# A hybrid decoder step on one core: first loads reordered, router operands swapped, last eviction in front of sums

## What was changed

- SP's first loads: the identity alone (the first 128 columns of the constants), x tile 0, `wq` in two halves with a semaphore each, x tile 1, `wkv`, the rest of the constants, x tiles 2 to 4. PE turns x tile 0, projects it with `wq` half by half (`first_queries`), turns x tile 1, and projects with `wkv`; x tile t+2 is turned behind `qkv(t)`. For all tiles but the first, ACT empties both halves of `xT`. POOL clears `qbd` later, before the pages of sequence 2.
- `keysT(0)` goes from behind the dots to a place in front of `rt(4)`, on PE and on ACT.
- `stnat` gets a place of its own and is issued behind the stores of k, ki and v.
- The router: w_router is the stationary operand (64 columns) and h moves, 512 columns at once (`rT`, 0) and 64 for the sample (`rT`, 1). Even and odd steps go to the two halves of the output partitions. ACT copies the result to `logitT`, and one product with a constant of two stacked identities (`stack`) adds the halves and turns them to token rows. `ROUTER_ORDER` follows.
- The `further` branch keeps its weights in the ring's slots, and the last two preloads come in front of it.
- In the last two rounds DVE adds units 0 to 3 and 4 instead of 0 to 4 and 5 to 7. Units 5 to 9 follow the last `y_half`.

```diff
-ROUTER_ORDER = [("hT", 0), ("hT", 1), ("hT", 2), ("hT", 3), ("r", 0), ("r", 1), ("hT", 4), ("r", 2), ("r", 3), ("r", 4)]
+ROUTER_ORDER = [("hT", 0), ("hT", 1), ("hT", 2), ("hT", 3), ("rT", 0), ("hT", 4), ("rT", 1), ("r", 0), ("r", 1), ("r", 2), ("r", 3), ("r", 4)]
...
-        stnat = at(PV + 28416, 512, DB * PST)
+        stnat = at(GATE + 36 * KB, 512, DB * PST)
...
+        ov_w13 = ring[0].rearrange("p (k n) -> p k n", k=KT)
+        ov_w2_rows = ring[1][:, 2 * D:4 * D]
...
         def _(sp):
-            sp.dma_start(cst, a["consts"]).then_inc(consts_in, 16)
-            for t in range(4):
-                sp.dma_start(xs[:, t, :], xp[:, t, :]).then_inc(x_in[t], 16)
-            sp.dma_start(xs[0:NS, 4, :], xsm).then_inc(x_in[4], 16)
+            sp.dma_start(ident, a["consts"][:, 0:P]).then_inc(ident_in, 16)
+            def load_x(t):
+                sp.dma_start(xs[0:ROWS[t], t, :], xp[:, t, :] if t < 4 else xsm).then_inc(x_in[t], 16)
+            load_x(0)
...
-            load_ring("wq")
+            sp.dma_start(ring_view("wq")[:, 0:KT // 2, :], RING_ITEMS[0][1][:, 0:KT // 2, :]).then_inc(wq_begun, 16)
+            sp.dma_start(ring_view("wq")[:, KT // 2:, :], RING_ITEMS[0][1][:, KT // 2:, :]).then_inc(ring_in[0], 16)
+            load_x(1)
             load_ring("wkv")
+            sp.dma_start(at(C0 + 4 * P, NCONST - P), a["consts"][:, P:NCONST]).then_inc(consts_in, 16)
+            for t in range(2, NT):
+                load_x(t)
...
             sp.wait_ge(h_stored, 16 * NT)
+            load_13(3, 3)
+            load_2(0, 0)
+            filled(sp, ("s13", NT - 1))
...
             sp.wait_ge(ov_done, rounds + 1)
-            load_13(3, 3)
-            load_2(0, 0)
...
-            filled(pool, ("xT", NT - 1, 0))
-            filled(pool, ("xT", NT - 1, 1))
-            nc.gpsimd.memset(qbd, 0.0).then_inc(blocks_cleared, 1)
             for t in range(NT):
+                if t == 2:
+                    filled(pool, ("xT", NT - 1, 0))
+                    filled(pool, ("xT", NT - 1, 1))
+                    nc.gpsimd.memset(qbd, 0.0).then_inc(blocks_cleared, 1)
                 if t in (2, 4):
                     some_keys(t // 2 + 1)
...
+            pool.dma_start(stnat, a["state_pool"][0].rearrange("b s n -> (b s) n")).then_inc(aux_in, 16)
             pool.dma_start(v_new, o["v_sample"][0].rearrange("b t d -> t b d")).then_inc(vnew_in, 16)
...
-            filled(pool, ("sc", 1, 4))
-            pool.dma_start(stnat, a["state_pool"][0].rearrange("b s n -> (b s) n")).then_inc(aux_in, 16)
...
+            def first_queries():
+                w = ring_view("wq")
+                b = claim(pe, ("q", 0))
+                for k in range(KT):
+                    if k == 0:
+                        pe.wait_ge(wq_begun, 16)
+                    if k == KT // 2:
+                        weights(pe, "wq")
+                    ins = mm(b[:, :], xT[:, k, span(0)], w[:, k, :], start=(k == 0), stop=(k == KT - 1))
+                fills(ins, ("q", 0))
...
             for t in range(1, NT):
                 qkv(t)
                 rt(t - 1)
+            keysT(0)
             rt(NT - 1)
...
-                read(pe, ("hT", t, 1))
+                if kind == "rT":
+                    read(pe, ("hT", (3, 4)[t], 1))
+                    c0, n = ((0, SEQ), (SEQ, NS))[t]
+                    b = claim(pe, ("rT", t))
+                    for k in range(0, KT, 2):
+                        for odd in range(2):
+                            ins = mm(b[64 * odd:64 * odd + 64, 0:n], wrout[:, k + odd, :], hT[:, k + odd, c0:c0 + n], start=(k == 0), stop=(k == KT - 2))
+                    fills(ins, ("rT", t))
+                    continue
+                read(pe, ("rT", t // 4))
                 key = ("r", t)
                 b = claim(pe, key)
-                for k in range(KT):
-                    ins = mm(b[0:ROWS[t], 0:NE], hT[:, k, span(t)], wrout[:, k, :], start=(k == 0), stop=(k == KT - 1))
-                fills(ins, key)
+                src = logitT[0][:, span(t)] if t < 4 else logitT[1]
+                fills(mm(b[0:ROWS[t], 0:NE], src, const("stack"), start=True, stop=True), key)
...
-                    for n in {UNROLL - 2: (0, 1, 2, 3, 4), UNROLL - 1: (5, 6, 7)}.get(k, ()):
+                    for n in {UNROLL - 2: (0, 1, 2, 3), UNROLL - 1: (4,)}.get(k, ()):
                         add_unit(n)
...
-            for n in range(8, len(EARLY_UNITS)):
+            for n in range(5, len(EARLY_UNITS)):
                 add_unit(n)
```

More of the change, by code:

```diff
@@ L155, in plan_banks, with turn_in @@
     add = lambda key, who: jobs.append((key, who))
-    for t in range(NT):
+    def turn_in(t):
         add(("xT", t, 0), "act")
-        add(("xT", t, 1), "dve")
+        add(("xT", t, 1), "dve" if t == 0 else "act")
     def qkv(t):
         add(("q", t), "dve")
+        if t == 0:
+            turn_in(1)
         add(("kv", t), "dve")
+        if t + 2 < NT:
+            turn_in(t + 2)
     def rt(t):
@@ L166, in rt, with kT @@
             add(("rt", t, i), "act")
+    def kT(b):
+        for i in range(4):
+            add(("kT", b, i), "act")
+    turn_in(0)
     qkv(0)
@@ L176, in plan_banks @@
             add(("dot", t, h), "act")
-    def kT(b):
-        for i in range(4):
-            add(("kT", b, i), "act")
-    kT(0)
     for b in range(DB):
@@ L1075, in copy, with turn_in, keysT @@
                 return nc.scalar.activation(out, in_, ACT.Copy, scale=scale)
-            for t in range(NT):
+            def turn_in(t):
                 b = take(act, ("xT", t, 0))
                 frees(copy(xT[:, 0:4, span(t)], b[:, :].rearrange("p (k n) -> p k n", k=4)[:, :, 0:ROWS[t]]), ("xT", t, 0))
+                if t > 0:
+                    b = take(act, ("xT", t, 1))
+                    frees(copy(xT[:, 4:8, span(t)], b[:, :].rearrange("p (k n) -> p k n", k=4)[:, :, 0:ROWS[t]]), ("xT", t, 1))
+            def keysT(b):
+                for i in range(4):
+                    bk = take(act, ("kT", b, i))
+                    frees(copy(kkT[b % 2][:, 512 * i:512 * i + 512], bk[:, :]), ("kT", b, i))
+            for t in range(3):
+                turn_in(t)
             for t in range(NT):
                 n = ROWS[t]
+                if t + 3 < NT:
+                    turn_in(t + 3)
+                if t == NT - 1:
+                    keysT(0)
                 for i in range(2):
@@ L1109, in _ @@
                 frees(nc.scalar.activation(relP[n % 4][:, 0:KEYS[t]], b[:, 0:KEYS[t]], ACT.Relu, scale=c_idx), ("dot", t, h))
-            def keysT(b):
-                for i in range(4):
-                    bk = take(act, ("kT", b, i))
-                    frees(copy(kkT[b % 2][:, 512 * i:512 * i + 512], bk[:, :]), ("kT", b, i))
             act.wait_ge(rel_used, 12)
-            keysT(0)
             for b in range(DB):
@@ L1340, in turn4, with turn_in @@
                 fills(ins, key)
-            pe.wait_ge(consts_in, 16)
-            for t in range(NT):
+            pe.wait_ge(ident_in, 16)
+            def turn_in(t):
                 pe.wait_ge(x_in[t], 16)
@@ L1373, in qkv @@
                     return
-                project(("q", t), t, weights(pe, "wq"), 512)
+                if t == 0:
+                    first_queries()
+                    turn_in(1)
+                else:
+                    project(("q", t), t, weights(pe, "wq"), 512)
                 project(("kv", t), t, weights(pe, "wkv"), KVW)
+                if t + 2 < NT:
+                    turn_in(t + 2)
             def rt(t):
@@ L1382, in rt, with keysT @@
                 turn4(("rt", t, 2), [rowsR[0:n, s, 8, :]], n)
+            def keysT(b):
+                s = b % KEY_SLOTS
+                pe.wait_ge(keys_by_sp[s], 32 * (NPG - POOL_PAGES) * (b // KEY_SLOTS + 1))
+                pe.wait_ge(keys_by_pool[s], 32 * POOL_PAGES * (b // KEY_SLOTS + 1))
+                for i in range(4):
+                    turn4(("kT", b, i), [knat[s][:, 4 * i + j, :] for j in range(4)], P)
             qkv(0)
@@ L1387, in _ @@
                 rt(t - 1)
+            keysT(0)
             rt(NT - 1)
             sel = const("sel", NS).rearrange("p (g q) -> p g q", g=2)
+            pe.wait_ge(consts_in, 16)
             b = claim(pe, ("wsel",))
```

38 lines of the change are left out of this document (23 added, 15 removed).

## The program it belongs to

```python
q, k, v, qi, ki, wi, u, ga, gb = split(x @ w_in)          # D_MODEL 1024, q and qi, k and ki get rotary
# indexer: score[t, s] = sum_h wi[t, h] * relu(qi[t, h] . ki[s]); keep the top 128 (prompt) or 256 (sample)
# attention over the kept keys only; sample keys are the paged cache plus the new ones
# pooling mixer: windows 2, 4, 8, 16 over u, preceded by 15 state rows of each sample sequence
h  = layer_norm(alpha * x + (sigmoid(ga) * (attn @ w_att_out) + sigmoid(gb) * (pool @ w_pool_out)) @ w_out)
s  = sigmoid(h @ w_router)                                # 64 experts in 8 groups, top 4 groups, top 8 experts
y  = swiglu(h, w_sh13, w_sh2) + sum_e combine[:, e] * swiglu(h, w_exp13[e], w_exp2[e])
h2 = layer_norm(alpha * h + y)
out = h2 + sigmoid(h2 @ w_ple_gate) * (p @ w_ple_in)
```

## Baseline

| | |
|---|---|
| median of 3 runs | 1354.5 us (1354.47 to 1356.53) |
| profiled execution, own time | 1358.17 us |
| its span, first to last instruction | 1356.5 us |
| PE busy | 1244.0 us (92%) |
| DVE busy | 675.9 us (50%) |
| POOL busy | 431.4 us (32%) |
| ACT busy | 308.0 us (23%) |
| mean granted clock of PE | 0.947 of full speed |
| moved by DMA | 317.41 MB, mean 234 GB/s |

### Its profile

The page is one execution under the profiler, slowest core; times in us unless marked ns, Lnnn a source line. Parts: engine busy times, 40 slices in busy tenths (PEclk is TensorE's granted clock), DMA queues, the critical chain, the costliest instruction groups (busy, mean ns, idle before and its releaser), DMA issues.

```text
span 1356.5 us, 22772 instructions
## 1 busy us (share of the span) xinstructions
PE 1244.0 (92%) x7601; PEld 535.5 (39%) x7601; DVE 675.9 (50%) x1506; ACT 308.0 (23%) x586; POOL 431.4 (32%) x546
## 2 busy tenths in 40 slices
PE   6989989999997899999899998989989999897897
PEld 3455544444454644474332332222322323232343
DVE  1337828966885442484434442434334333434784
ACT  1027674543543300040011110111101111111211
POOL 4544518013332000100443444443443444241011
PEclk8988999999997799969999998999999999899899
DMA  8251230031111490131799999999999999999741
GB/s 255 65 162 48 63 96 6 0 125 66 48 46 34 153 364 22 43 151 58 270 362 413 415 414 415 398 418 388 418 411 395 391 407 402 405 398 367 274 155 39
DMA packets 92606, 317.41 MB, mean 234 GB/s; under 512 B 42361, under 2 KB 44061, under 8 KB 76152
## 3 DMA queue, kind: packets, MB, share of 16 engines
q1 hardware_dynamic: 68640, 268.58, 51.6%
q0 software_dynamic: 23904, 48.03, 9.8%
HBM read 298.62 MB, written 30.60 MB: 243 GB/s over the span
## 4 chain that ended last, share of the span: by engine, by line
PE 72%; DMA 12%; DVE 7%; issue 4%; ACT 2%; POOL 1%; SPq 0%; DVEq 0%; POOLq 0%; PEldq 0%; ACTq 0%
PE ps L1689 21%; PE ps L1365 12%; PE ps L1704 8%; DMA arena<-in_w_exp 6%; PE ps L1622 4%; PE ps L1351 3%; DMA arena<-y_rows 3%; PE ps L1339 3%; PE ps L1611 3%; PE ps L1440 3%; DVE arena L2360 2%; PE ps L1491 2%; PE ps L1595 2%; PE ps L1514 2%; ACT arena L1075 1%
## 5 line engine op out<-in xcount | busy, mean ns | idle before, releaser
L1689 PE MATMUL ps<-arena 128*32 128x512 f32 x3072 | 356.8, 618 | 41.0 <-issue 29.1
L1004 POOL DMA_INDIRECT arena<-h_rows,arena x192 | 193.8, 1010 | 325.9 <-DVE arena L2196 272.8
L1075 ACT ACTIVATE arena<-ps 128x512 f32<-128x512 f32 (+9 forms) x270 | 121.9, 482 | 384.6 <-PE ps L1339 210.6
L1689 PEld LDWEIGHTS ps<-arena 128*32 128x32 f32 x3072 | 102.8, 113 | 261.6 <-issue 259.2
L1704 PE MATMUL ps<-arena 128*32 128x512 f32 x1536 | 173.9, 592 | 1.8 <-DMA arena<-in_w_exp 1.2
L1365 PE MATMUL ps<-arena 128*128 128x512 f32 (+1 forms) x384 | 169.2, 596 | 5.2 <-DMA arena<-in_w_in 5.2
L2183 DVE TENSOR_SCALAR arena<-ps,arena 128x9 f32<-128x9 f32 x48 | 10.9, 226 | 222.4 <-DMA y_rows<-arena 190.6
L1365 PEld LDWEIGHTS ps<-arena 128*128 128x128 f32 x384 | 72.5, 193 | 94.2 <-issue 93.7
L1279 ACT ACTIVATE arena<-ps 128x256 f32<-128x256 f32 x48 | 18.4, 384 | 400.0 <-PE ps L1689 400.0
L1704 PEld LDWEIGHTS ps<-arena 128*32 128x32 f32 x1536 | 52.1, 110 | 114.3 <-issue 111.6
L1339 PE MATMUL ps<-arena 128*128 128x128 f32 (+2 forms) x471 | 70.4, 297 | 23.0 <-DMA arena<-in_x_prompt 8.3
(11 more groups left out here) (223 smaller groups left out, 1412.6 us busy)
## 6 DMA issues: line engine op xcount, KB each, us to landing
arena<-in_w_exp SPq DMA_DIRECT2D x64, 2048.0 KB, 17.5
arena<-in_w_exp SPq DMA_DIRECT2D x64, 1024.0 KB, 16.3
arena<-in_w_in SPq DMA_DIRECT2D x6, 2048.0 KB, 10.9
arena<-y_rows SPq DMA_DIRECT2D x21, 512.0 KB, 8.0
arena<-in_x_prompt SPq DMA_DIRECT2D x8, 512.0 KB, 6.2
arena<-in_w_out SPq DMA_DIRECT2D x2, 2048.0 KB, 14.0
arena<-in_w_ple_gate SPq DMA_DIRECT2D x1, 4096.0 KB, 14.5
arena<-h_rows,arena POOLq DMA_INDIRECT x192
```

Of the source, the lines that this page charges most:

```text
L1004: pool.indirect_dma_start(out=xg[k % 2][:, 256 * j:256 * j + 256], out_offset=None, in_=h_quarters, in_offset=bass.IndirectOffsetOnAxis(ap ...
L1075: return nc.scalar.activation(out, in_, ACT.Copy, scale=scale)
L1689: ins = mm(ps[k % 2][w, :], xgT[k % 2][:, kk, w], w13[c % 4][:, kk, :], start=(kk == 0), stop=(kk == KT - 1))
```

## On the chip

New time over old: 0.9835, so faster.

The changed kernel took 1334.35 us (median of 4 runs, 1332.11 to 1335.18) against 1355.51 us before: a ratio of 0.9835 with an interval of 0.9818 to 0.9852, or 21.2 us less by the medians. A later series gave 1334.43 us and again 0.9835. The forecast was 1336.

The account below looks back on a forecast made before the run. Transfers were taken to bound the expert rounds, and PE nearly everything outside them. Terms 5.3 + 1.8 + 3.5 + 6.0 + 2.0 = 18.6 us off the median 1354.5 gave 1335.9, forecast 1336, range 1325 to 1346.

Parts of the forecast that it names:

- A: First loads: the new order lands `wkv` earlier and q(1) starts sooner; gain 5.3 us, ends 2.0 and 7.0.
- C: Load of `stnat`: 3.22 us of DMA and 0.3 of handover leave the path; gain 3.5 us, up to 5.0.
- E: The end: the last `y_half` moves earlier and the wait for the last choices shrinks; gain 2.0 us, ends 0 and 3.1.
- R2: Rival: part of A is given back by late `wkv`, half clock in q(0) or late key pages; 1340 us, chance 0.18.
- R1: Rival: dots at full clock, 7.9 us instead of 15.72, late pages leaving 4.5 of the gain; 1331.5 us, chance 0.17.
- B: `keysT(0)` ahead of `rt(4)`: fewer banks for ACT behind the dots, transposes in PE's gap; net gain 1.8 us.
- D: Router: fewer, wider records on PE start s13 earlier, and DVE's choosing follows; gain 6.0 us, ends 3.5 and 8.5.
- F: The two preloads of 3 MB move ahead of the `further` branch, and nobody waited for them; gain 0.
- R3: Rival: the expert block goes slower; under 389.5 GB/s all 18.6 us would be lost; chance 0.05.
- R4: Rival: the expert block gives 7.5 us in addition because 3 MB leave the queue; 1328.5 us, chance 0.03.

Follow-up runs that it names:

- e1: Only the new order of first loads, tiles turned one by one and later clearing of `qbd`, on the kernel before: 1348.87 us, ratio 0.9934.
- e9: The changed kernel with four additional products that nobody reads in the two gaps ahead of the dots: 1331.05 us, ratio 0.9815.
- e11: The changed kernel timed again with no edit: 1334.43 us, ratio 0.9835.
- e4: The changed kernel with the old router (h stationary, 80 records of 64 columns, old order): 1341.7 us, ratio 0.9884.
- e5: The changed kernel with the old places of the sums, units 0 to 4 and 5 to 7 in the last two rounds: 1336.43 us, ratio 0.9852.
- e7: The changed kernel with tile 0's last choices loaded ahead of tile 1's three loads and SP's wait for the units: 1332.45 us, ratio 0.9831.
- e6: The changed kernel with the two preloads of 3 MB put back behind the count and the branch: 1334.28 us, ratio 0.984.

## Review

### Why the prediction was right, and where its terms were off

The forecast, 1336 (range 1325 to 1346), was 1.65 us above the result. Its two main claims hold: PE (and the waits on its path) sets the time outside the experts, and the block of experts moves with its start. That it came so near is in part luck: the gain was 21.2 us and not 18.6, A and C were too low and E too high, and the base of 1354.5 lay 1.0 below the 1355.51 that was measured beside the result. By the terms:

**A, forecast 5.3, measured 6.8.** The landings were worked out rightly, `wkv` a little too late (20.3; issued at 3.40 and 15.4 us under way it was there at 18.8). The step that failed is "PE is idle for about 2 us before kv(0), and I let kv(0) pay the 1.7": q(0) started at 9.74, later than "about 9", took 8.95 us (1090 ns a record at first, 635 later, though the clock column shows 1.00 for all of 9 to 18 us), and so ended when `wkv` was there. PE had no gap and kv(0) ran at 1.00. The stated alternative, 7.0 at full clock, was the right one. R2 is refuted: e1 shows all of A at `st`, and the key pages, though now 1.8 us late at keysT(7), were covered by ACT. The margin of 5 us on which R1 and R2 reckon was misread, though: in before the last page, issued at 176.42, took 5.0 us beside the same 2048 KB and landed at 181.43, and PE waited 0.19 us for it. There was no margin.

**B, forecast 1.8, measured 1.9.** Both steps are in the trace. R1 did not happen in this kernel, for the reason given against it: 2.75 of the gap's 3.42 us are still idle and the dots ran at 0.50. With the gaps closed (e9) the dots took 8.00 us (7.9 forecast), and late pages took some of it back. The price was nearly right: 3.4 us stayed, by the medians of e9 and e11, where R1 had 4.5. That the time met R1's, 1331.05 against 1331.5, is luck: the changed kernel beside it, 1334.43, was itself 1.5 below the forecast. The Trainium skill, TensorE: Matmul & The Clock Gate, Why this matters for your kernels, says to avoid long idle gaps between bursts of matmuls. The trace of e9 agrees in direction, 8.00 against 15.02 us, but the gaps closed there, 1.65 and 1.10 us, are shorter than those the page warns of. e9 also puts products between transposes, so it does not show whether the idle time or the missing products brought the clock down.

**C, forecast 3.5, measured 3.7 and 2.6.** The wait was sized rightly. What was mis-sized is "up to 5.0 if the products behind it no longer start at half clock": that stood only as a high end. It should have been in the sum, since the profile of before already showed the price: the timeline of PE there, behind the same product `st`, has a first gate product of 8.37 us and a second of 7.13:

```profile
...
205.98 8.37 PE L1365 MATMUL ps<-arena 128*128 128x512 f32 x16
...
214.98 7.13 PE L1365 MATMUL ps<-arena 128*128 128x512 f32 x16
...
```

The 1.24 us between them, and 1.1 us in the small products ahead of the first one (clock 0.58 there), are what was left out.

**D, forecast 6.0, measured 6.7.** s13 moved by 7.1 against e4 and e1, by 6.8 against before. rT(0) took 5.63 us (5.3 forecast), mostly at half clock (0.56 from 562 to 567 us), behind 0.69 us for ACT that the sum had left out. What was too dear is the rest: rT(1) took 0.69 us (1.8 forecast, lowest bound 1.5), the five `r` 1.36 (1.9). Its 64-column weight loads overlap more than the lower bound, "16 records overlapping in pairs, 1.5", allowed: 16 of them, 137 ns each, fill 0.5 us. The Trainium skill, TensorE: Matmul & The Clock Gate, Part 2, has it that a weight load goes by its columns. PE's weight loads by shape from 569 to 571.2 us (busy us, mean ns of one) agree in direction, 137 against 191 ns, though not in proportion:

```profile
...
L1705 PEld LDWEIGHTS ps<-arena 128*128 128x128 f32 x8 | 1.0, 191 | 0.1
L1698 PEld LDWEIGHTS ps<-arena 128*64 128x64 f32 x16 | 0.5, 137 | 0.8 <-ACT arena L1095 0.8
...
```

The step "DVE has just become equal to PE" was off: it looks at the count, but PE waits for DVE's lists behind it, and did so for 2.37 us in before already. That wait grew to 3.14 us. From the w_out product, s13 starts 6.8 us earlier and, now at full clock, ends 8.1 us earlier, but the lists come only 6.6 us earlier: there DVE ends last, and sets what D is worth.

**E, forecast 2.0, measured 0.2 (0 to 1).** The forecast had the order right: SP reaches the load behind tile 1's, 15.9 us behind the last down product (16.7 forecast). The step that failed is the time to land. I took the 7.1 us of before; behind 1.5 MB issued 1.4 us ahead it took 10.8 (1235.88 to 1246.70), as the pair of e5 and the changed kernel shows. e7, where this load goes first, has no second wait at all.

**F, forecast 0, measured 0** (e6). R3 and R4 are refuted: 403 GB/s in the block (402 before), and from round 2 to the last down product 562.0 us (562.3).

The errors (A +1.5, B +0.1, C +2.8, D +0.7, E -1.8) add up to 3.3 us; the medians, 21.2 against 18.6, show 2.6.

### What to carry to other kernels

A wait that is removed on PE is worth more than its length where half clock follows it in the profile: compare the first product behind the wait with its equal further on, and put the difference into the sum. A load that is issued earlier need not land earlier; count the bytes issued around it, not only the event it waits for, and read a margin from the landing, not from the issue. And read a part from distances between fixed points in many profiles: totals that differ by 2 us (e5) pointed at the wrong code.

### What the runs showed of the hardware that was not expected

- **Half clock can outlast full work.** In the eleven profiles without fillers the 12 dots ran back to back for 14.4 to 15.7 us, with a mean clock of 0.50 to 0.55, and the clock never rose in them. It stayed at 1.00 throughout when products closed the gaps ahead of them (8.00 us), over 64 rows and over 128 (7.90) alike. Closing two gaps of 1.65 and 1.10 us brought 7 us; whether the idle time or the kind of work between them counts is not shown.
- **An episode moves on.** A gap filled behind the count kept the gathering products fast (3.67 us instead of 6.59) and half clock came in round 1 of the experts instead (8.77 us instead of 7.07). So of the 2.9 us won in one place 1.7 were lost in the next.
- **Small loads wait beside a large one.** A key page of 32 KB took 1.9 us to land, and 6.1, 5.0 and 3.6 us (the changed kernel, before, e9) while 2048 KB issued by SP were under way.
- **The same instructions took 254.5 to 255.3 or 256.8 us** from the second gate product to the first one with `w_att_out`, and in one profile with the same code ahead of it the first gate product took 8.83 us instead of 7.13. Single profiles of one kernel differ by such steps of 1.7 to 2 us.
